# A fused encoder block on eight cores: twelve of sixteen x tiles and all keys transposed by DMA

**Profile.** The page is one execution under the profiler, slowest core; times in us unless marked ns, Lnnn a source line. Parts: engine busy times, 40 slices in busy tenths (PEclk is TensorE's granted clock), DMA queues, the critical chain, the costliest instruction groups (busy, mean ns, idle before and its releaser), DMA issues.

```text
span 352.0 us, 6324 instructions; the slowest of 8 cores (350.2 to 352.0 us)
## 1 busy us (share of the span) xinstructions
PE 310.4 (88%) x1772; PEld 155.8 (44%) x1772; DVE 240.9 (68%) x410; ACT 214.8 (61%) x416; POOL 41.7 (12%) x94
## 2 busy tenths in 40 slices
PE   0399769998999999997999999997999998996992
PEld 0278434553444444543444444543444444542440
DVE  3435880888997474888987465888756568885455
ACT  3658746887686227869675237857664243696463
POOL 8331300001211010001220010000000121000000
PEclk9999999999999999999999999999999999999997
DMA  6999999998262845100253832000503143200114
GB/s 170 225 235 230 166 193 195 191 181 142 66 175 92 162 167 194 47 1 1 103 137 122 180 138 104 0 3 1 119 2 119 62 179 133 109 1 0 61 61 179
DMA packets 25233, 40.85 MB, mean 116 GB/s; under 512 B 16240, under 2 KB 16368, under 8 KB 24432
## 3 DMA queue, kind: packets, MB, share of 16 engines
q1 hardware_dynamic: 21312, 26.22, 24.1%
q0 software_dynamic: 3744, 14.22, 21.7%
q10 hardware_dynamic: 144, 0.02, 0.0%
HBM read 38.94 MB, written 8.39 MB: 134 GB/s over the span
## 4 chain that ended last, share of the span: by engine, by line
PE 62%; ACT 12%; issue 10%; DVE 10%; DMA 3%; DVEq 1%; POOL 1%; ACTq 0%; POOLq 0%
PE ps L326 35%; PE ps L434 14%; PE ps L347 6%; DMA on<-x 3%; PE ps L305 3%; DVE bb L882 2%; ACT sx L676 1%; DVE yb L976 1%; ACT Rbf L661 1%; ACT sa L716 1%; ACT sa L556 1%; ACT em L647 1%; ACT L716 1%; ACT rso L680 1%; DVE kinv L904 1%
## 5 line engine op out<-in xcount | busy, mean ns | idle before, releaser
L326 PE MATMUL ps<-hT,wg 128*128 128x512 bf16 x640 | 145.8, 379 | 3.9 <-ACT sa L716 3.8
L326 PEld LDWEIGHTS ps<-hT,wg 128*128 128x128 bf16 x640 | 61.3, 98 | 74.1 <-issue 5.9
L434 PE MATMUL ps<-wout,mixT 128*128 128x512 bf16 x256 | 56.5, 379 | 1.6 <-DVE mixT L1004 1.6
L326 PE MATMUL ps<-hT,wp 128*128 128x512 bf16 x224 | 51.3, 379 | 1.4 <-DVE yb L987 1.4
L434 PEld LDWEIGHTS ps<-wout,mixT 128*128 128x128 bf16 x256 | 25.0, 98 | 32.5 <-issue 3.4
L326 PEld LDWEIGHTS ps<-hT,wp 128*128 128x128 bf16 x224 | 21.3, 97 | 25.5 <-issue 1.9
L716 ACT ACTIVATE sa<-ps 128x512 f32<-128x512 f32 x32 | 18.7, 597 | 17.4 <-PE ps L326 13.9
L347 PE MATMUL ps<-wp,hT 128*128 128x512 bf16 x96 | 22.7, 379 | 0.0
L918 DVE CAST_PREDICATED scm<-cb_sb,sx 128x512 bf16<-128x512 uint16 x16 | 10.9, 685 | 15.7 <-PE sx L371 15.7
L1014 DVE TENSOR_TENSOR on<-ps,on 128x512 f32<-128x512 f32 x16 | 11.1, 691 | 14.9 <-PE ps L434 14.9
L617 ACT ACTIVATE tt<-ps 128x512 f32<-128x512 f32 x16 | 9.6, 599 | 18.7 <-PE ps L326 13.1
(11 more groups left out here) (140 smaller groups left out, 472.6 us busy)
## 6 DMA issues: line engine op xcount, KB each, us to landing
wg<-w_g POOLq DMA_DIRECT2D x5, 1024.0 KB, 41.8
xa<-x SPq DMA_DIRECT2D x9, 512.0 KB, 4.9
bb<-x SPq DMA_DIRECT2D x8, 512.0 KB, 4.2
on<-x SPq DMA_DIRECT2D x8, 512.0 KB, 4.3
out<-on SPq DMA_DIRECT2D x8, 512.0 KB, 2.7
out<-bb SPq DMA_DIRECT2D x7, 512.0 KB, 2.9
wp<-w_p POOLq DMA_DIRECT2D x12, 256.0 KB, 19.0
wout<-w_out POOLq DMA_DIRECT2D x1, 2048.0 KB, 67.8
```

Of the source, the lines that this page charges most:

```text
L326: ins = pe.matmul(bank[:], w, hT[j % 2][:, k, :], start=(k == 0), stop=(k == 7))
L434: ins = pe.matmul(bank[:], mixT[:, k, i * 128:(i + 1) * 128], wout[:, k, hf * 512:(hf + 1) * 512], start=(n == 0), stop=(n == 7))
```

**Old kernel.**

- time, median of 3 runs: 353.69 us (353.58 to 355.38)
- the profiled execution's own time: 353.54 us
- its span on the slowest core: 352.0 us
- TensorE busy: 310.4 us (88%)
- VectorE busy: 240.9 us (68%)
- ScalarE busy: 214.8 us (61%)
- GpSimd busy: 41.7 us (12%)
- mean DMA rate over the span: 116 GB/s

**Reference program.**

```python
h = rmsnorm(x, norm_gain)
q, f_logit, i_in, z_a, u, gate_b, gate_c, z_b = split(h @ w_in, 8)   # 8 groups of 512 columns
f = lb + (1 - lb) * sigmoid(f_logit); k = 1 - f
o_a = rmsnorm_by_head(hgrn2(q, log(f), k, i_in)) * silu(z_a)         # 4 heads of 128, a scan over chunks
o_b = rmsnorm_by_group(gate_b * causal_conv3(gate_c * u)) * silu(z_b)
x = x + concat(o_a, o_b) @ w_out
return rmsnorm(x, final_norm_gain)
```

**Modification.**

- Tiles 4 to 7 of x (block 1) are transposed by DMA from SyncE's queue, as blocks 2 and 3 were; so are the keys of block 0. TensorE's transposes and the copies out of PSUM for them are gone. Tiles 6 and 7 are normalised into the buffers rso and rsc instead of xn.
- In the start-up the forget projection of head 0 stands between the transposes of tiles 2 and 3, heads 1 to 3 run on all 512 tokens at once, all value evictions are on ScalarE, and VectorE and ScalarE have another order. The load of fgbc waits behind the DMA transposes of start-up and no longer for the weights of u.
- In each region: square_y(j, 0) goes ahead of rstd_o(j, 1) and exps(j+1, 3); the fourth x tile of block j+2 is squared after the silus and normalised after the first residual; the first output tile of each region runs the first seven products of both halves before the last product of either (first_outproj).

```diff
...
-            return xn[t % 2][:] if t < 8 or t % 4 < 2 else em[t % 2][:].bitcast(BF16)
+            if t < 4 or t % 4 < 2:
+                return xn[t % 2][:]
+            return ((rso, rsc) if t < 8 else em)[t % 2][:].bitcast(BF16)
...
-            if t < 8:
-                return (v_hT if t % 2 else a_hT), t // 2 + 1
-            return d_hT[t % 4], 16 * (t // 4 - 1)
+            if t < 4:
+                return ((v_hT, 1), (v_hT, 2), (a_hT, 1), (v_hT, 3))[t]
+            return d_hT[t % 4], 16 * (t // 4)
...
                 return hT_ready(4 * j + i)
-            if kind == GV:
-                return (v_v, i + 1) if n <= 2 else (a_v, n - 2)
-            return {GF: a_tanh, GQ: v_q, GU: a_u, GGC: v_cu, GGB: v_y, "sc": v_scm, "o": v_on,
-                    "so": a_ors, "sc2": a_crs, "k": a_kt}[kind], n
+            return {GF: a_tanh, GV: a_v, GQ: v_q, GU: a_u, GGC: v_cu, GGB: v_y, "sc": v_scm, "o": v_on,
+                    "so": a_ors, "sc2": a_crs}[kind], n
...
                 sp.wait_ge(v_xn, t + 1)
-                if t % 4 == 0:
+                if t >= 8 and t % 4 == 0:
                     sp.wait_ge(ps.full, ps.get((GZB, t // 4 - 2, 3))[1])
...
-                if h == 0:
+                if j and h == 0:
                     sp.wait_ge(sx.full, sx.get(("u", j - 1, 3))[1])
...
             sp.dma_start(out=gbc[:], in_=ng_d).then_inc(d_gbc, 16)
-            sp.wait_ge(d_w[GU], 16)
+            for t in range(4, 8):
+                transpose_x(t)
+            for h in range(4):
+                transpose_k(0, h)
             sp.dma_start(out=fgbc[:], in_=fg_d).then_inc(d_fgbc, 16)
...
-            def forget_half(sub, hf):
+            def first_forget(hf):
...
                 if hf == 0:
-                    bank, prev = ps.put((GF, 0, sub))
-                    pe.wait_ge(d_wp[sub], 16)
+                    bank, prev = ps.put((GF, 0, 0))
+                    pe.wait_ge(d_wp[0], 16)
                 else:
-                    bank, _ = ps.get((GF, 0, sub))
-                if sub == 0:
-                    for t in (2 * hf, 2 * hf + 1):
-                        pe.wait_ge(*hT_ready(t))
+                    bank, _ = ps.get((GF, 0, 0))
+                for t in (2 * hf, 2 * hf + 1):
+                    pe.wait_ge(*hT_ready(t))
                 ts = slice(hf * 256, hf * 256 + 256)
                 for k in range(8):
-                    ins = pe.matmul(bank[:, ts], wp[:, sub, k, :], hT[0][:, k, ts],
-                                    start=(k == 0), stop=(k == 7))
+                    ins = pe.matmul(bank[:, ts], wp[:, 0, k, :], hT[0][:, k, ts], start=(k == 0), stop=(k == 7))
                 if hf:
...
                     pe.wait_ge(*read(prev))
-                if j == 0 and g == GQ:
-                    pe.wait_ge(d_wp[8 + sub], 16)
+                if j == 0 and g in (GF, GQ):
+                    pe.wait_ge(d_wp[4 * WP.index(g) + sub], 16)
                 elif j == 0 and sub == 0:
...
                 if g == GF and sub == 0:
-                    for t in range(4 * j + (2 if j == 1 else 0), 4 * j + 4):
+                    for t in range(4 * j, 4 * j + 4):
                         pe.wait_ge(*hT_ready(t))
...
                 ins.then_inc(ps.full, 1)
-
-            def k_tokens(j, i):
-                bank, prev = tr.put(("k", j, i))
-                if prev:
-                    pe.wait_ge(*read(prev))
-                if i == 0:
-                    pe.wait_ge(v_kinv, 4 * j + 4)
-                for h in range(4):
-                    ins = pe.transpose(bank[:, h * 128:(h + 1) * 128],
-                                       kinv[:, h, i * 128:(i + 1) * 128], ident)
-                ins.then_inc(tr.full, 1)
...
                 if i == 0:
-                    pe.wait_ge(a_v, 4 * j + 2)
-                if i == 0 and j == 0:
-                    pe.wait_ge(v_v, 2)
-                if j == 0:
-                    pe.wait_ge(a_kt, i + 1)
-                elif i == 0:
+                    pe.wait_ge(a_v, 4 * j + 4)
                     for h in range(4):
-                        pe.wait_ge(d_kt[h], 16 * j)
+                        pe.wait_ge(d_kt[h], 16 * j + 16)
                 for h in range(4):
...
                     pe.wait_ge(*read(prev))
-                if j == 0 and i == 0 and hf == 0:
-                    pe.wait_ge(d_wo, 16)
                 for n, k in enumerate(z_order(j)):
-                    if i == 0 and hf == 0:
-                        pe.wait_ge(v_mix, 8 * j + n + 1)
                     ins = pe.matmul(bank[:], mixT[:, k, i * 128:(i + 1) * 128],
...
+            def first_outproj(j):
+
+                order = z_order(j)
+                halves = []
+                for hf in range(2):
+                    bank, prev = ps.put(("out", 4 * j, hf))
+                    if prev:
+                        pe.wait_ge(*read(prev))
+                    if j == 0 and hf == 0:
+                        pe.wait_ge(d_wo, 16)
+                    for n in range(7):
+                        if hf == 0:
+                            pe.wait_ge(v_mix, 8 * j + n + 1)
+                        pe.matmul(bank[:], mixT[:, order[n], 0:128], wout[:, order[n], hf * 512:(hf + 1) * 512],
+                                  start=(n == 0), stop=False)
+                    halves.append(bank)
+                pe.wait_ge(v_mix, 8 * j + 8)
+                for hf in range(2):
+                    pe.matmul(halves[hf][:], mixT[:, order[7], 0:128], wout[:, order[7], hf * 512:(hf + 1) * 512],
+                              start=False, stop=True).then_inc(ps.full, 1)
+
             pe.wait_ge(d_cb, 16)
-            for t in range(4):
+            for t in range(3):
                 transposes(t)
+            first_forget(0)
+            transposes(3)
+            first_forget(1)
+            for h in range(1, 4):
+                inproj(0, GF, h)
             for h in range(4):
-                forget_half(h, 0)
-                forget_half(h, 1)
-            first_values(0)
-            transposes(4)
-            first_values(1)
-            first_values(2)
-            transposes(5)
-            first_values(3)
-            inproj(0, GQ, 0)
-            transposes(6)
-            inproj(0, GQ, 1)
-            transposes(7)
-            inproj(0, GQ, 2)
-            inproj(0, GQ, 3)
+                first_values(h)
+            for h in range(4):
+                inproj(0, GQ, h)
             for j in range(NB - 1):
                 for i in range(4):
-                    if j == 0:
-                        k_tokens(j, i)
                     inproj(j + 1, GF, i)
...
                     inproj(j, GZB, c)
-                for i in range(4):
+                first_outproj(j)
+                for i in range(1, 4):
                     outproj(j, i, 0)
...
                 inproj(j, GZA, h)
-            for i in range(4):
+            first_outproj(j)
+            for i in range(1, 4):
                 outproj(j, i, 0)
...
                     act.wait_ge(a_ssq, t)
-                if t >= 8 and t % 4 == 0:
+                if t >= 12 and t % 4 == 0:
                     act.wait_ge(v_mix, 2 * (t - 8))
                     act.wait_ge(a_ssq2, t - 8)
+                elif t >= 8 and t % 4 == 3:
+                    act.wait_ge(v_mix, 2 * (t - 11) + 8)
                 act.activation(out=junk, in_=x_tile(t), func=AF.Square,
...
                     act.wait_ge(v_mix, 2 * t + 8)
+                    act.wait_ge(a_ssq, min(t + 12, NT))
                 act.activation(out=junk, in_=xout[t % 4], func=AF.Square,
...
                          in_=src.rearrange("p (q t) -> p q t", q=8)).then_inc(a_hT, 1)
-
-            def copy_k(j, i):
-                bank, full = tr.get(("k", j, i))
-                act.wait_ge(tr.full, full)
-                act.copy(out=ktok[:, i, :], in_=bank[:, 0:512]).then_inc(a_kt, 1)
...
                 if n % 8 == 1:
-                    act.wait_ge(a_ssq, min(4 * j + 12, NT))
+                    act.wait_ge(a_ssq, 4 * j + 11 if j + 2 < NB else NT)
                     act.wait_ge(a_ssq2, 4 * j)
...
             rstd_x(3)
-            copy_hT(0)
             copy_hT(2)
...
             act.activation(out=pd[:, 24:25], in_=epsb[:], func=AF.Tanh).then_inc(a_tab, 1)
+            square_x(4)
             tanh_f(0, 0)
-            tanh_f(0, 1)
-            square_x(4)
-            tanh_f(0, 2)
-            tanh_f(0, 3)
-            log_f(0, 0)
-            log_f(0, 1)
             square_x(5)
-            log_f(0, 2)
-            log_f(0, 3)
+            for h in range(1, 4):
+                tanh_f(0, h)
+            for h in range(4):
+                log_f(0, h)
+            square_x(6)
+            first_v(0)
             exps(0, 0)
-            copy_hT(4)
+            first_v(1)
+            square_x(7)
             first_v(2)
-            square_x(6)
             exps(0, 1)
             first_v(3)
-            square_x(7)
             exps(0, 2)
-            copy_hT(6)
             exps(0, 3)
```

(64 more changed lines are left out.)

**Estimate beforehand.** TensorE, busy 88% of the span, was taken to set the end nearly everywhere. From 353.7 us, 5 us off in the start-up and 3 in the regions gave 345.7 us, between 341.0 and 351.5; faster 0.86, same 0.06, slower 0.08.

**Effect.** Change in run time: +11.6%.

| | before | after |
|---|---|---|
| time, median of the undisturbed runs | 353.89 us | 395.48 us (392.71 to 397.86) |
| ratio | | 1.116, 95% interval 1.106 to 1.126 |
| the profiled execution's own time | 353.54 us | 392.71 us |
| its span | 352.0 us | 391.2 us |
| TensorE busy | 310.4 us (88%) | 310.2 us (79%) |

A fourth run of after, 436.67 us, had one die at a lower clock and is left out. The change costs 41.6 us by the medians and 39.2 us of span in the two profiles, with no more work on TensorE. (353.89 us is the median of four runs of before; the experiments compare with seven others, median 354.24 us.)

The account below looks back on a forecast made before the run.

Parts of the forecast that it names:

- The last x transpose takes 7 to 8 us under load: Start-up: the DMA transpose of block 1's last x tile takes 7 to 8 us while weights fill the DMA engines.
- Only the last tile's own transpose counts: Start-up: block 1's forget products wait for the last x tile's DMA transpose, 7 to 8 us after normalisation at 40 to 41.
- The other side: 17 us for a transpose, 357 us: Start-up: transposes queue among weight loads, 17 us or more instead of 8; block 1 at 57 us; about 357 us; slower 0.08.
- The keys land before the first state update needs them: Start-up: the keys' own DMA transposes land before the first state update needs them; no size given.
- The weights of gate_b land about when they are wanted: Start-up: the weights of gate_b land about when TensorE comes to them; no size given.
- TensorE and VectorE get through the start-up sooner: Start-up: fewer transposes and PSUM copies; block 1 starts about 48 us instead of 51, passes forget products some 5 us earlier.
- The regions gain 3 us: Regions: waits for csq (3.9 us) and mixT (1.6 us) are the target; other waits shift, so 3 us gained.

**Why the prediction was wrong.**

The forecast was 345.7 us, 5 us gained in the start-up and 3 in the regions; measured were 395.5 us.

The cause is that the weights were still being loaded. The DMA engines served the packets of SyncE's queue and those of the weights one for one (409 and 405 of them between 52 and 70 us, 1,330 of each between 32 and 78), and a weight packet carried 7.4 KB where a transpose packet carried 0.24 KB. The four x transposes are some 4,220 packets; by 78 us 1,418 of them had got through, since from 32 us on they got through no more packets than the weights did. The rest went as the weights ended, w_out landing at 89.5 us and the last x tile at 93.9. TensorE stood still for 47.3 us before the forget products of block 1. With the weights' packets cut to about half a kilobyte and the same bytes in the same order, block 1 started at 59.9 us instead of 94.1 and the kernel took 359.7 us, in one run; with five weight groups and w_out held back until the transposes had landed, it started at 44.8 us and the kernel took 358.0. The packets of the two queues counted 1,330 to 1,330 here and 1,544 to 1,544 with small weight packets. The Trainium skill, "DMA: Bandwidth & Descriptors", section on queues, rings and completion order, says that an engine goes round the queues that have work, a whole packet of each in turn; the trace agrees, with these two pairs of counts, which are sums over all engines.

The steps of the prediction in turn:

- *The last x transpose takes 7 to 8 us under load.* This failed. It was normalised at 41.3 us, much as forecast (40 to 41), and landed at 93.9, 52.6 us later. I had taken the slowdown of a plain 512 KB load, 12.8 us against 4.2, as the measure for a transpose of 3.2 us (in full it would have made 9.8, not 7 to 8). Such a load is about 140 packets (two of them and little else made 288), an x transpose some 1,056, and beside the weights each packet waits its turn: the slowdown goes by packets, not by bytes. The trace before had the numbers: 16,240 packets under 512 B with 20 transposes in the run, and 3,744 packets for all 14.22 MB of GpSimd's queue, which carries the weights.
- *Only the last tile's own transpose counts.* This failed with it. SyncE issues in order and was held 24.6 us in the issue of tile 5 and 34.1 us in that of tile 6, so tile 7, ready at 41.3 us, was issued at 86.9.
- *The other side: 17 us for a transpose, 357 us.* The direction and the cause, transposes queueing among the weight loads, were named, but its size was far too small: 17 us is about what the slowest group of plain 512 KB loads took before (17.2 us in the median of three), where the last tile took 52.6 us from its normalisation to its landing. All slower outcomes together were given a chance of 0.08.
- *The keys land before the first state update needs them.* No run with the DMA transposes shows a wait of TensorE for them.
- *The weights of gate_b land about when they are wanted.* In the kernel after this was not tested, since TensorE came 42 us late; the slowest of the five group loads took 60.2 us from issue to landing, against 56.1 before. With all these weights held back until the transposes had landed they did come late: issued at 50.3 us instead of 17.7, they cost TensorE 11.3 us of wait for the groups u, gate_c and gate_b, and that kernel took 358.0 us against 354.2 of before. Before the change the DMA engines' busy share over the first 80 us was already 1.00, so there was little room to make up a hold of 33 us. The work that had been moved to them, TensorE's transposes, was 4.0 us by their lengths.
- *TensorE and VectorE get through the start-up sooner.* This held. TensorE was done with block 0's queries at 46.8 us, and VectorE's last decayed query was ready at 48.9 us, against 51.6 before.
- *The regions gain 3 us.* This held. With the region changes alone the kernel took 350.2 us against 354.2, a ratio of 0.988 (0.986 to 0.990): TensorE's waits for the buffers csq (3.9 us) and mixT (1.6 us) went, and that for yb rose from 1.4 to 3.7 us.

The pause has a second, small price. TensorE stopped at 46.8 us, its granted clock was 0.50 (1.2 GHz) from 50 to 94 us and 0.56 on average from 94 to 98, and the 32 forget products that follow the pause took 8.8 us; 32 products of that shape later in the same run, at the full clock, took 7.1.

**What to carry to other kernels.**

Before a DMA transpose is put next to a bulk load, count packets, not bytes. While the load lasts, what the transpose waits for is its own number of packets times the time of one of the other queue's packets. An estimate from this run: 405 weight packets on 16 engines in 18 us are 0.7 us each, and an x transpose of 1,056 packets has 66 on each engine, so 47 us; the first three tiles took 34.1, 62.1 and 38.3 us from issue to landing, the last two of them helped by the end of the weights. One queue that issues in order passes the delay on to all behind it. The DMA view of the profile gives the packets of each queue for any stretch.

Where the DMA engines are already full, a transpose on TensorE that takes half a microsecond in a gap can be cheaper than one on the DMA engines. Here the kernel with TensorE's transposes and the region changes took 350.2 us; with DMA transposes it took 358.0 with the weights held back and 359.7 with small weight packets. To start DMA transposes only after the weights have landed was not tried in the start-up; in the later blocks, with the weights landed, an x transpose took about 3.2 us.

**What the runs showed that was not expected.**

- Packets of two queues go one for one, whatever their size: 1,330 to 1,330 with weight packets of several KB (7.4 KB between 52 and 70 us), and 1,544 to 1,544 with packets of 0.5 KB.
- The issue of a DMA transpose can hold its sequencer for 34.1 us; with hardly any weights in flight it took 1.2 to 2.9 us.
- An x transpose of 256 KB is some 1,056 packets and a key transpose of 128 KB some 544, where a plain load of 512 KB is about 140.
- DMA transposes alone on the engines moved 270 GB/s (40 to 42 us, weights held back), no less than the loads' 236 between 5 and 25 us; beside the weights they moved 0.10 MB in 18 us, under 6 GB/s.
